# VectorE's slot order in a mixer and expert-lookup kernel: mixing pieces moved from the end of the slot to its beginning

**Trace summary.** How to read it: one execution, slowest core, us unless ns; L and a number is a source line. 1 busy time by engine, 2 the same in 40 slices (tenths; PEclk the granted TensorE clock), 3 DMA queues, 4 the chain that set the end, 5 groups by cost and what they waited for, 6 DMA issues and landing times.

```text
span 3158.1 us, 36246 instructions
## 1 busy us (share of the span) xinstructions
PE 2631.0 (83%) x12372; PEld 1676.4 (53%) x12372; DVE 2132.8 (68%) x5237; ACT 792.0 (25%) x1766; POOL 1625.0 (51%) x1567
## 2 busy tenths in 40 slices
PE   8999998656777767878687787665999999899998
PEld 6898644224344344544353453443666666566664
DVE  4441665457979778797887887774677755556555
ACT  2232222112323223242232232774111101000001
POOL 0000356567666666564655565764455564455553
PEclk9999999877888878887898788777999999999999
DMA  7103789899999999998999999999999999999997
GB/s 256 48 28 137 250 306 347 308 393 365 370 392 379 362 378 386 355 378 302 383 344 347 355 381 347 391 370 382 360 372 374 387 402 403 383 401 403 402 401 299
DMA packets 339759, 1075.93 MB, mean 341 GB/s; under 512 B 33972, under 2 KB 74104, under 8 KB 338552
## 3 DMA queue, kind: packets, MB, share of 16 engines
q0 software_dynamic: 221184, 805.40, 66.5%
q1 hardware_dynamic: 118392, 268.21, 22.8%
HBM read 1031.13 MB, written 42.35 MB: 340 GB/s over the span
## 4 chain that ended last, share of the span: by engine, by line
PE 55%; DVE 17%; DMA 13%; issue 6%; ACT 5%; POOL 3%; SPq 0%; DVEq 0%; ACTq 0%; POOLq 0%
PE bank L2177 19%; PE xs_ahead L2177 16%; PE xs L2177 15%; DVE work L1990 6%; PE acc L2177 5%; DMA weights<-u_blocks 4%; DMA work<-expert_u,chosen 3%; DVE work L1635 2%; POOL work L1240 2%; POOL work L1220 2%; DVE work L1643 2%; ACT work L1260 1%; DMA m_top<-top_dram 1%; DMA out<-y 1%; DVE rest L1874 1%
## 5 line engine op out<-in xcount | busy, mean ns | idle before, releaser
L1220 POOL DMA_INDIRECT work<-expert_u,chosen x716 | 770.8, 1077 | 831.1 <-DVE dots L1990 351.1
L1240 POOL DMA_INDIRECT work<-expert_v,idx_v x516 | 523.3, 1014 | 463.0 <-PE acc L2177 319.5
L1990 DVE CUSTOM_DVE_ANT_0 work<-work,xs 128x1024 f32<-128x1024 f32 x420 | 507.8, 1217 | 45.4 <-DMA work<-expert_u,chosen 14.8
L2177 PE MATMUL bank<-weights 128*128 128x256 f32 x2048 | 470.6, 384 | 43.4 <-DMA weights<-u_blocks 42.8
L2177 PE MATMUL xs_ahead<-work 64*128 64x128 f32 (+3 forms) x1746 | 423.9, 400 | 85.8 <-ACT weights L1260 42.3
L2177 PEld LDWEIGHTS bank<-weights 128*128 128x128 f32 x2048 | 393.5, 193 | 151.5 <-issue 79.1
L1990 DVE CUSTOM_DVE_ANT_0 work<-work 128x1024 f32<-128x1024 f32 x296 | 361.4, 1223 | 160.0 <-DMA work<-expert_u,chosen 155.6
L2177 PE MATMUL acc<-work,lw 128*32 128x512 f32 x2064 | 331.6, 702 | 75.3 <-DMA work<-expert_v,idx_v 69.5
L2177 PEld LDWEIGHTS xs_ahead<-work 128*128 128x128 f32 (+1 forms) x1746 | 259.8, 213 | 241.3 <-issue 203.7
L1635 DVE TENSOR_TENSOR work<-work,weights 128x256 f32<-128x256 f32 x128 | 54.6, 426 | 375.9 <-ACT work L1507 322.9
L2177 PE MATMUL bank<-weights,n2T 128*128 128x256 f32 x1024 | 269.7, 423 | 37.5 <-ACT lw L1260 32.6
(11 more groups left out here) (281 smaller groups left out, 3503.4 us busy)
## 6 DMA issues: line engine op xcount, KB each, us to landing
weights<-u_blocks SPq DMA_DIRECT2D x128, 512.0 KB, 14.4
work<-expert_v SPq DMA_DIRECT2D x128, 512.0 KB, 13.9
work<-kv_dram SPq DMA_DIRECT2D x72, 256.0 KB, 6.6
w_dram<-weights SPq DMA_DIRECT2D x8, 2048.0 KB, 10.7
weights<-w_dram SPq DMA_DIRECT2D x32, 512.0 KB, 17.8
weights<-w_in SPq DMA_DIRECT2D x6, 2048.0 KB, 19.3
work<-expert_u,chosen POOLq DMA_INDIRECT x716, 8.2
mix_dram<-work SPq DMA_DIRECT2D x34, 256.0 KB, 3.6
```

The lines of the kernel that those rows point to most:

```text
L1220: pool.indirect_dma_start(out=slot(s), out_offset=None, in_=expert_u, in_offset=bass.IndirectOffsetOnAxis(ap=chosen[:, G % PICKED_HEADS, k ...
L1240: pool.indirect_dma_start(out=slot(s), out_offset=None, in_=expert_v, in_offset=bass.IndirectOffsetOnAxis(ap=picks, axis=0)).then_inc(v_la ...
L1990: nc.vector.tensor_tensor_reduce(slot(s), slot(s), rows, 1.0, 0.0, ALU.mult, ALU.add, dots[:, d:d + 1]).then_inc(dotted, 1)
L2177: return nc.tensor.matmul(out_, lhsT, rhs, start=start, stop=stop, skip_group_check=True)
```

**Starting point.**

| what | value |
|---|---|
| time, median of 3 runs | 3157.54 us (3153.84 to 3163.1) |
| time of the profiled execution | 3159.85 us |
| span of the profile | 3158.1 us |
| PE busy | 2631.0 us (83%) |
| DVE busy | 2132.8 us (68%) |
| POOL busy | 1625.0 us (51%) |
| ACT busy | 792.0 us (25%) |
| bytes moved by DMA | 1075.93 MB, mean 341 GB/s |
| chain that ended last | PE 55%, DVE 17%, DMA 13%, issue 6%, ACT 5%, POOL 3% |

**Reference program.**

```python
def block(bi):                                  # stick-breaking attention, 128 queries
    z = jnp.einsum('bhtd,bhsd->bhts', qb, kh)
    lneg = jnp.where(mask, jax.nn.log_sigmoid(-z), 0.0)
    rexcl = lax.cumsum(lneg, axis=3, reverse=True) - lneg
    A = jnp.where(mask, jnp.exp(jax.nn.log_sigmoid(z) + rexcl), 0.0)
    return jnp.einsum('bhts,bhsd->bhtd', A, vh)
...
h = h + jnp.concatenate([ym, ys], axis=-1) @ w_out[l]
...
def block(xt):                                  # experts, 128 tokens
    q = (xt @ w_query).reshape(T, Hh, 2, PEER_HALF)
    s = jnp.einsum('thpc,pnc->thpn', q, sub_keys)
    sv, si = lax.top_k(s, K)
    cand = (sv[:, :, 0, :, None] + sv[:, :, 1, None, :]).reshape(T, Hh, K * K)
    cidx = (si[:, :, 0, :, None] * N_KEYS + si[:, :, 1, None, :]).reshape(T, Hh, K * K)
    fv, fi = lax.top_k(cand, K)
    eidx = jnp.take_along_axis(cidx, fi, axis=-1)
    g = jax.nn.softmax(fv, axis=-1)
    ue = expert_u[eidx]
    ve = expert_v[eidx]
    act = jax.nn.gelu(jnp.einsum('td,thkd->thk', xt, ue), approximate=False)
    return jnp.einsum('thk,thkd->td', (g * act), ve)
```

**Patch.** In VectorE's slot loop the call of `mixing` moves from the last place of the slot to the first. No instruction is added or taken away, and no other engine's program changes.

```diff
             for T in range(0, GT + 2):
                 for n in range(0 if T else SLOTS + FIRST_SLOT, slots(T)):
                     s = (T - 1) * SLOTS + n
                     I, o = divmod(T * SLOTS + n, TOPK)
+                    for M, m in mixed_at(s):
+                        mixing(M, m)
                     if 0 <= I - STREAM < HEADS:
                         dot(I - STREAM, o)
                     if o == 1 and 0 <= I - WEIGH < HEADS:
                         weigh(I - WEIGH)
...
                     for f in finishing(T, n - (OUT_AT - FINISH_AT if T <= GT else 4)):
                         make_out(f)
-                    for M, m in mixed_at(s):
-                        mixing(M, m)
```

**Effect.** The kernel now needs 0.98% more time.

The change makes the kernel slower: 3188.53 us (median of 9, 3172.67 to 3200.82) against 3157.03 us (median of 10) on the same chip, a ratio of 1.0098, 95% interval 1.0078 to 1.0118. That is 31.5 us.

What follows compares the result with a forecast made beforehand. DMA was taken to nearly bound the mixing stage (share 0.98 and 0.94 from 630 to 1700 us). Terms -30 + 39 + 5 gave +14 us, halved to +7 us for the nearly full DMA: 3164 us, between 3125 and 3208.

Steps and rivals of the forecast that it cites:

- VectorE's program is a loop: In VectorE's slots during mixing: the move removes no work between mixing pieces; dots, weights and routing come up to one slot (about 3 us) later.
- The gain: In the mixing, TensorE waits 60.0 us, 23 times, for VectorE's attention pieces; half should go, 30 us.
- The rival forecast: If TensorE's attention steps set the mixing slot's pace and late weights are covered: about 3128 us; faster had chance 0.33.
- The cost of the late weights: At TensorE's turning of weights: some 30 heads inside the mixing each pay perhaps 1.3 us more, 39 us.
- the gather buffers absorb late dots: In the mixing, gather buffers several slots deep help absorb most of VectorE's 47 us added idle time; 5 us counted.
- VectorE's waits for TensorE: VectorE reaches its 47 waits (92.1 us) before its dot, adding about 1 us each; mostly absorbed, 5 us counted.
- halving the sum: Over the mixing, the nearly full DMA was taken to halve the summed loss of +14 us to +7 us.

**Why the prediction was right.**

The main cause: VectorE makes the weights of each head behind the mixing pieces of their slot instead of ahead of them, and TensorE, which has the transposition of those weights at a fixed place of its own program, stands there 91.4 us instead of 31.4 us, in 25 places instead of 12. With nothing else changed than the weights computed one slot later, and mixing, dots and routing in their old order, that wait became 106.9 us and the kernel took 3198.81 us, a ratio of 1.0129 to the kernel before. With the whole change in place and only TensorE's transposition moved one slot later, the wait was 40.7 us and the kernel took 3164.82 us, 24 us less than the change's 3188.53.

Point by point:

- The forecast was slower, 3164 us in a range of 3125 to 3208; measured were 3188.53 us, 31.5 us more than before against 7 forecast. The direction and the mechanism of the cost were right, the size was too small. Part of it is luck: the range is 83 us wide, from 32 us below the time of before to 51 us above it, and slower had a chance of only 0.38.
- That VectorE's program is a loop, so that the move shifts the dots, weights and routing against the mixing and removes nothing between two mixing pieces, held: VectorE's busy time is 2132.5 us after and 2132.8 before.
- The gain was put at 30 us, half of the 60.0 us that TensorE waited for VectorE's attention pieces. That wait fell by 14.6 us, to 45.4. A second row of the same kind, its wait for pieces that VectorE writes in another line of its program, nearly all of them attention, was not in the sum and fell by 13.2 us, from 17.3 to 4.1. Together 27.8 us went, so the size came out right by a term that was left out. The rival forecast, that all 60 us would go and the time fall to 3128 us, needed the late weights to be covered, and they were not.
- The cost of the late weights was put at 39 us, 1.3 us for each of some 30 heads. The wait rose by 60 us, which is 2.0 us over the same 30 heads. This is the main mis-sized term. At one head the trace shows why 1.3 us was too little: what now stands ahead of the weights there is two pairs of attention instructions of 1.29 us each, and TensorE's wait grew from 3.25 to 6.94 us.
- That the gather buffers absorb late dots held. GpSimd waits 101 us longer for dots with the change (451.8 against 351.1), but with the weights put back ahead of the mixing it waited 448.9 us and the kernel took 3155.0 us, a ratio of 0.9993 (0.9979 to 1.0008) to before.
- VectorE's waits for TensorE rose by 18 us, to 110.5, where 5 us had been counted as a cost. They are not the cost: with the dot put back ahead of the mixing they were 138.0 us, and the kernel took 3158.73 us, the time of before.
- The step that failed most plainly is halving the sum, from 14 to 7 us, for the nearly full DMA. In the stretch where most of the time is lost (from dot 192 of VectorE to dot 512) the DMA share was 0.94 before and 0.93 after, and the loss was not halved: with the measured waits the sum is -27.8 + 60 = 32 us, and the time rose by 31.5. That these agree so well is partly chance, as the table below shows.

The waits are no price list, and that part is settled only in its ends. This is what the kernels had, in the order of TensorE's wait for the weights; the third column adds its two waits for attention pieces:

| kernel | wait for the weights, us | with the waits for attention, us | time against before |
|---|---|---|---|
| before, transposition a slot later | 14.2 | 114.9 | 1.0001 |
| before | 31.4 | 108.7 | 1 |
| weights ahead of the mixing | 39.9 | 90.8 | 0.9993 |
| the change, transposition a slot later | 40.7 | 110.6 | 1.0022 |
| only the routing behind the mixing | 48.8 | 111.2 | 0.9981 |
| dot ahead of the mixing | 67.5 | 126.7 | 1.0003 |
| the change | 91.4 | 140.9 | 1.0098 |
| before, weights a slot later | 106.9 | 174.0 | 1.0129 |

Up to 67.5 us of the wait for the weights cost at most 0.4%; at 91.4 us and more it costs 1% and more. The reason that the runs show is that TensorE's waits take each other's place. At one head in the change TensorE waits 6.94 us for the weights and then 0 for the attention's data, where it had waited 3.25 and 2.78 us. And with the transposition alone moved a slot later in the kernel before, the wait for the weights fell by 17.2 us, its two waits for attention pieces rose together by 23.4, and the time stayed. But the three waits together are no exact price either: 126.7 us came without a loss, 18 us more than before, while the change pays nearly all of its 32. What covers those 18 us was not shown by an experiment, and no kernel lies between 67.5 and 91.4 us of the wait for the weights.

Nor does the trace show that the slower clock is a cause. Of the 25.6 us between dots 192 and 512, 18.4 are TensorE's idle time and 7.2 its busy time, at a mean granted clock of 0.83 instead of 0.84. With only the routing behind the mixing TensorE was busy for 774.9 us in the same dots, at 0.83 as well, and that kernel lost nothing (3151.01 us).

**What to carry to other kernels.**

In a loop of fixed engine programs, moving a piece from the end of a turn to its beginning does not shorten the path between two such pieces; it makes all else on that engine later against it, so look for the neighbour that waits for that "else" at a fixed place of its own program. Price it by that neighbour's wait, and compare a move on the waiting side (here the transposition one slot later), which here undid 24 of the 31.5 us without touching the reordered engine. A wait's total is no price, so look at the waits that may take its place before you price one: 100 us more on GpSimd cost nothing here, and of TensorE's wait for the weights the first 67.5 us cost at most 0.4%, while 91.4 us came with a loss of 1%.

**What the runs showed of the hardware.**

TensorE's granted clock has a mean of 0.81 to 0.83 in the mixing from 630 to 1700 us, between its two levels of 1.2 and 2.4 GHz (0.5 and 1), against 0.97 in the dense stretch, where the engine is busy for 496 of 520 us. Within the mixing the amount of idle time alone does not give the clock. Between dots 192 and 512 TensorE idled 241.8 us at a mean of 0.84 in the kernel before. These are the same dots with the dot put back ahead of the mixing, and then with only the routing behind the mixing:

```profile
963.00:1980.10 1017.10, 764.95 (x3822) 438.73 (x3818) 833.90 (x2355) 309.34 (x662) 606.06 (x638) 0.85 0.94 358
955.70:1969.40 1013.70, 774.88 (x3822) 440.50 (x3818) 833.13 (x2354) 309.21 (x662) 607.29 (x637) 0.83 0.94 360
```

The first idled longer (252.1 us) at a higher mean, 0.85, and the second less (238.8 us) at a lower one, 0.83. Each is one profiled execution, so the difference of 0.02 is small; it went with about 10 us of TensorE's busy time for the same recorded matmuls (3822), and the kernel with the lower clock there was not the slower one.
